# Weight loads of 1 MB issued as two transfers of 512 KB, with rows of 4 KB

**Profiler page.** The page is one execution under the profiler, slowest core; times in us unless marked ns, Lnnn a source line. Parts: engine busy times, 40 slices in busy tenths (PEclk is TensorE's granted clock), DMA queues, the critical chain, the costliest instruction groups (busy, mean ns, idle before and its releaser), DMA issues.

```text
span 200.8 us, 2475 instructions; the slowest of 8 cores (197.4 to 200.8 us)
## 1 busy us (share of the span) xinstructions
PE 177.8 (89%) x962; PEld 95.2 (47%) x962; DVE 79.2 (39%) x156; ACT 74.3 (37%) x129; POOL 28.0 (14%) x64
## 2 busy tenths in 40 slices
PE   8399999999999899997999989970999999998591
PEld 8278778996475343326634323320223335762120
DVE  0286768797323999489953030010001010110002
ACT  2276912318998997996120110300101000400001
POOL 6042002254802141011110001000000000000000
PEclk9969999999999999999999999997579999999998
DMA  5999999999999999999999999999999999999701
GB/s 117 274 321 303 339 326 341 333 336 341 325 341 343 336 338 328 334 349 323 318 335 348 335 338 328 325 343 324 339 339 348 325 344 328 346 346 340 239 31 52
DMA packets 9376, 62.34 MB, mean 310 GB/s; under 512 B 1170, under 2 KB 1298, under 8 KB 2324
## 3 DMA queue, kind: packets, MB, share of 16 engines
q1 hardware_dynamic: 9220, 62.15, 92.8%
q10 hardware_dynamic: 144, 0.03, 0.2%
HBM read 61.92 MB, written 0.26 MB: 310 GB/s over the span
## 4 chain that ended last, share of the span: by engine, by line
PE 52%; DMA 35%; ACT 6%; DVE 3%; SPq 2%; issue 1%; POOL 0%; DVEq 0%; ACTq 0%
DMA late<-in_wts 17%; DMA gf_rows<-in_gf 14%; PE ps L1016 12%; PE ps L1112 10%; PE ps L1255 7%; PE ps L1082 5%; DMA raw<-in_wts 4%; PE ps L1276 2%; PE ps L1095 2%; PE ps L1207 2%; PE ps L1096 2%; PE ps L1094 2%; PE ps L1197 1%; SPq L413 1%; PE ps L1124 1%
## 5 line engine op out<-in xcount | busy, mean ns | idle before, releaser
L1016 PE MATMUL ps<-x_hl,w_hi 128*128 128x512 f32 x64 | 19.7, 406 | 3.8 <-ACT w_hi L557 3.8
L1255 PE MATMUL ps<-late,mix 128*64 128x512 f32 (+1 forms) x128 | 18.2, 432 | 0.0
L1016 PEld LDWEIGHTS ps<-x_hl,w_hi 128*128 128x128 f32 x64 | 12.5, 197 | 6.5 <-issue 4.0
L1082 PE MATMUL ps<-xc,gw 128*128 128x512 f32 x32 | 15.1, 605 | 0.0
L1255 PEld LDWEIGHTS ps<-late,mix 128*64 128x64 f32 x128 | 8.3, 138 | 10.1 <-issue 9.8
L1016 PE MATMUL ps<-x_hl,w_lo 128*128 128x512 f32 x32 | 12.4, 427 | 0.0
L600 ACT ACTIVATE lru<-lru,dec 128x512 f32<-128x512 f32 x16 | 12.2, 817 | 0.0
L710 ACT ACTIVATE s_buf<-ps,st 128x512 f32<-128x512 f32 (+1 forms) x3 | 2.0, 652 | 27.1 <-PE ps L1255 27.1
L1112 PE MATMUL ps<-raw,xg 128*64 128x128 f32 (+2 forms) x88 | 11.0, 402 | 0.0
L980 DVE COPY mix<-ps 128x512 f32<-128x512 f32 (+1 forms) x2 | 1.2, 624 | 24.4 <-PE ps L1226 24.4
L596 ACT ACTIVATE lru<-ps,hb 128x512 f32<-128x512 f32 x16 | 10.4, 691 | 0.6 <-PE ps L1082 0.4
(11 more groups left out here) (212 smaller groups left out, 307.8 us busy)
## 6 DMA issues: line engine op xcount, KB each, us to landing
late<-in_wts SPq DMA_DIRECT2D x21, 1024.0 KB, 22.7
raw<-in_wts SPq DMA_DIRECT2D x19, 1024.0 KB, 20.8
lru<-in_wts SPq DMA_DIRECT2D x6, 1024.0 KB, 27.4
gw<-in_wts SPq DMA_DIRECT2D x2, 1024.0 KB, 26.3
xc<-in_wts SPq DMA_DIRECT2D x2, 1024.0 KB, 27.0
xs<-in_wts SPq DMA_DIRECT2D x2, 1024.0 KB, 29.1
small<-in_w_small SPq DMA_DIRECT2D x1, 1280.0 KB, 25.2
raw<-in_xT SPq DMA_DIRECT2D x2, 512.0 KB, 8.0
```

What stands on the lines that cost most here:

```text
L1016: return mm(ps[:, n, :], unit(u, 2)[w][:, i, P * n:P * n + P], x_hl[:, k, x, :], start=start, stop=stop)
L1082: mm(ps[:, gate_bank(pair, part), :], gw[:, d, part, n, :], xc[:, n, :], start=True, stop=True).then_inc(gate_done, 1)
L1255: ins = mm(ps[OWN * side:OWN * side + OWN, bank, at:at + width], h2T[:, j // 2, j % 2, :], raw_slot(l)[:, col:col + width], start=not j, s ...
```

**Timings so far.**

| | before |
|---|---|
| time, median of 3 runs | 202.06 us (201.46, 202.06, 209.29) |
| the profiled execution's own time | 202.62 us |
| span of its slowest core (core 6) | 200.8 us |
| spans of the 8 cores | 197.4 to 200.8 us |
| granted TensorE clock, mean of the dies | 0.963 and 0.962 |
| moved by the DMA engines of core 6 | 62.34 MB in 9376 packets |

**Computes.**

```python
h = rmsnorm(x, norm1_g)
proj = h @ w_in                      # q_a, kv_a, k_rope, lru_x, lru_y, gate logits
attn = mla_mixer(proj parts) @ w_o_attn
rec = (gelu(lru_y) * rglru_bidir(lru_x)) @ w_o_lru
x = x + (sigmoid(g_a) * attn + sigmoid(g_r) * rec) @ w_out
h2 = rmsnorm(x, norm2_g)
x = x + (silu(h2 @ w_ffn_gate) * (h2 @ w_ffn_up)) @ w_ffn_down     # D_FF = 2816
out = rmsnorm(x, final_g)
```

**Change tried.** The 51 native loads ahead of the last one are issued as two transfers of 512 KB as well. Each transfer fills half of the columns of the slot in all 128 partitions, with rows of 4 KB; the host lays each half out as one closed piece of memory. Both transfers of a load add to the same semaphore, 16 each, and a consumer waits for both. Order, slots, bytes and products stay as they are.

```diff
         def slot_count(l):
 
-            return len([i for i in range(l + 1) if SLOT[i] == SLOT[l] and i not in X_LOADS])
+            return sum(1 + (i in NATIVE) for i in range(l + 1) if SLOT[i] == SLOT[l] and i not in X_LOADS)
 
@@ load(l), in the program of SyncE
                     for i in range(2):
                         sync.dma_start(raw_slot(l)[:, 1024 * i:1024 * i + 1024], closed_half(l, i)).then_inc(last_in[i], 16)
+                    return
+                if l in NATIVE:
+
+                    for i in range(2):
+                        sync.dma_start(raw_slot(l)[:, 1024 * i:1024 * i + 1024], closed_half(l, i)).then_inc(raw_in[slot], 16)
                     return
@@ the layout on the host
-        if l in (0, N_LOADS - 1):
+        if l == 0 or l in NATIVE:
             wts[l] = np.stack(np.split(wts[l], 2, axis=1)).reshape(P, 2048)
```

**Forecast.** The prediction took the stream of weights, at the DMA queue's rate, to bound the kernel. It added 0.7 us for completions and nothing for rows or issues to 202.1 us, giving 202.8 us, range 199.5 to 207.0 us.

**After the run.** The edit cost 1.5% of the run time.

| | before | after |
|---|---|---|
| time, median of 6 runs | 201.91 us (201.46 to 209.29) | 209.35 us (205.04 to 210.38) |
| ratio of the undisturbed runs | | 1.015, 95% interval 1.010 to 1.020 |
| DMA rate from 60 to 180 us, the 8 cores | 335 to 337 GB/s | 327 to 329 GB/s |
| spans in the profiled execution | 197.4 to 200.8 us | 199.9 to 202.3 us on cores 0 to 5, 207.0 and 207.2 us on cores 6 and 7 |

The change makes the kernel 1.5% slower, 3 us. The two undisturbed runs after the change took 205.04 and 205.36 us.

What follows compares the result with a forecast made beforehand.

Steps and rivals of the forecast that it cites:

- within 2%: Whole kernel: the forecast class for a time within 2% of before, given a chance of 0.68.
- the stream of weights bounds the kernel: DMA queue: engines busy all the time from 15 to 110 us at 331 to 336 GB/s, so time follows its rate.
- the queue stays fed: DMA queue: transfers wait tens of microseconds, so it stays fed even if the lead shrinks by half.
- the added issues are off the path: SyncE: 51 added issues at 0.33 us; it needs 0.7 us for what the engines move in 3.1 us.
- rows of 4 KB cost nothing: DMA engines: 7.5 to 10 us showed 333 GB/s when all are busy, as fast as rows of 8 KB; 0 us.
- the completions cost 0 to 2 us: DMA engines: 51 added transfers with 16 completion signals each, estimated at 0 to 2 us, entered as 0.7 us.
- The slower case that was named: Native loads: halves cost engine time, 309 instead of 336 GB/s for 53.5 MB, giving 216 us; slower by over 2% had 0.22.

**Why the prediction missed the size of the effect.**

The change makes the kernel 1.5% slower (ratio 1.015, interval 1.010 to 1.020), because each of the 6,528 additional rows takes one of the 16 DMA engines about 10 ns on average, and the stream of weights sets the end. In the records of single packets a row of 8 KB takes 309 ns and two rows of 4 KB take 318 ns. The likeliest case of the prediction was 202.8 us, 0.7 us over before; the runs in which no core had a lowered TensorE clock took 205.0 and 205.4 us. The range and "within 2%" held, with a loss four times as large as the one forecast; they held because the price of a row is small, and not because the sum had it.

- **That the stream of weights bounds the kernel, and its rate sets the end: right.** On a core whose clock didn't differ, the last awaited load landed at 193.4 instead of 190.3 us, and the core's span grew by the same 3 us, from 198.8 to 201.8 us.
- **That the queue stays fed although it reaches less far ahead: right.** Loads land some 16 us after their issue instead of some 22 us, and the DMA engines' busy share between 60 and 180 us is still 1.00.
- **That the added issues are off the path: right.** With the rows of 4 KB kept and the issues and completions back at one for each load, the rate was 326 to 329 GB/s, the same as with the change (327 to 329 GB/s), so taking them away gains nothing.
- **That rows of 4 KB cost nothing: wrong, and this is the step that failed.** It was read from one stretch of 2.5 us near the start, on one core: 320 GB/s at a busy share of 0.96. The count of bytes was right, all rows in it were of 4 KB, but the stretch can't carry a difference of 2%: the 8 cores of the same execution show 265 to 334 GB/s in it, and single rows of 8 KB take from 309 to over 600 ns. Over 120 us in mid-stream the cores agree within 1%, at 335 to 337 GB/s before and 327 to 329 GB/s after. With one transfer of 1 MB and rows of 4 KB the runs in which no core's clock was lowered took 1.017 of the time before, and with rows of 2 KB 1.057, at 310 to 316 GB/s. So the term is the rows': about 3 us instead of 0.
- **That the completions cost 0 to 2 us, 0.7 us in the sum: about right in size, and not what made the kernel slower.** A signal takes 9 ns in the packet records, so the 51 more of each engine are 0.5 us. The times don't resolve it: with each load as four transfers of 256 KB with rows of 2 KB the kernel took 214.96 us, with one transfer and the same rows 214.70 us.
- **The slower case that was named, 216 us by a rate of 309 GB/s with 4 KB rows: the right mechanism, far too large.** Its rate came from 2 us at the end of the stream, on one core; the 8 cores show 291 to 354 GB/s there. Measured in mid-stream the rate is 328 GB/s, and by it 53.5 MB take 163.1 instead of 159.2 us, 3.9 us more; 3.1 us came out, which fits a rate that didn't fall between 30 and 60 us.

A rival that fell too is the order of the reads in memory: with the two rows of a partition side by side instead of 512 KB apart the rate between 60 and 180 us was 325 to 327 GB/s, no better.

The Trainium skill, "DMA: Bandwidth & Descriptors", section "Why small descriptors are slow (HBM only)", names a fixed overhead of about 3 cycles for each packet inside the DMA engine and 32 bytes of descriptor metadata for each operation. With the 850 MHz of its section "Where 436 GB/s comes from", 3 cycles are an estimate of 3.5 ns. The direction agrees with the runs; they show 9 ns for a packet that nothing holds up, and by the rates 8 ns (3.1 us over the 408 additional rows of an engine) to 13 ns (325 GB/s side by side), so the measurement decides. What within the engine takes this time, no run here shows.

**What to carry to other kernels.**

Where the DMA engines are busy all the time, keep the rows as long as the slot allows: here each halving of a row to 4 KB and then to 2 KB cost, at the same bytes, 2% and then 5% more of the rate. Splitting a load while its consumer still waits for all of it gained nothing here; whether it pays where a consumer starts on the first part, no run here tested. A load that has to be split is better split by columns over all partitions than by partitions. To price a change of 2% in a stream, compare a long stretch in mid-stream on all cores; a few microseconds on one core differ by more than that.

**What the runs showed that was not expected.**

A load of 1 MB cut into two transfers by partitions, 64 rows of 8 KB each, fell from 336 GB/s to 236 to 283 GB/s on seven cores between 60 and 180 us, with all engines busy, and one core kept 326 GB/s. In the packet records the median row of 8 KB took 468 to 561 ns on the seven cores and 387 ns on that one, instead of 309 ns. With four parts of 32 partitions the slowest core moved 228 GB/s. The Trainium skill, "DMA: Bandwidth & Descriptors", "Rules for kernel authors", advises against two transfers to disjoint halves of the partitions, as they serialize on the same engines; the runs agree and show more than that, a kernel with a median of 271 us instead of 202 to 204 us. Its section "The descriptor swizzle" tells that partitions 0 to 63 are reached through the even ports of the on-chip memory and 64 to 127 through the odd ones. By that each half would use 8 of the 16 ports, an estimate of half of the 435 GB/s that its section "Where 436 GB/s comes from" gives, 218 GB/s, near the slowest cores. No run here tells the ports from another cause, or why one core lost so much less.
